# A depthwise convolution of 31 taps in four column tiles, with its input shifted by DMA through DRAM

## What was changed

The 128 channels of a chunk are cut into four parts b of 32. DMA stores u of a chunk to DRAM (uds) and loads it back four times, as u4: the partitions 32s to 32s+31 hold the 32 channels of part b, shifted by s columns. A 128x32 matrix then holds four taps of 32 channels, and eight of them (m) cover 32 taps, the last with weight zero. Each goes to 32 partitions of the bank, so that a convolution is 32 matmuls with 128 rows and 32 columns of weights, the part b changing from one to the next. Per block SyncE issues 4 stores and 16 loads, ahead of the second store of x2s. GpSimd builds the smaller matrices in four operations instead of eight. The counters ms0 to ms3 and mso of GpSimd become one.

```diff
+    convp = din("convp", [128, 4 * 4 * 8])
+    uds = nc.dram_tensor("uds", [4, 128, 542], BF16, kind="Internal").ap()
...
-    diag = at("diag", HID, [128, 124, 128], BF16)
+    diag = at("diag", HID, [128, 4, 32, 32], BF16)
+    u4 = at("u4", HID + 8192, [128, 4, 4, 540], BF16)
+    cwp = at("cwp", HID + 25472, [128, 128], F32)
+    emask = at("emask", HID + 25984, [128, 32], BF16)
...
+        def store_u(g, c):
+            e.wait_ge(*W("u", g, c))
+            e.dma_start(out=uds[c], in_=u[:, c, :]).then_inc(*Dm("u_out%d" % c, g))
+
+        def load_u4(g, c):
+            e.wait_ge(*W("u_out%d" % c, g))
+            if g:
+                e.wait_ge(*W("cv_ps", g - 1, c))
+            elif c == 0:
+                e.wait_ge(*W("diag", 0))
+            for s in range(4):
+                n = 539 if s == 3 else 540
+                e.dma_start(out=u4[32 * s:32 * s + 32, c, :, 0:n], in_=uds[c].rearrange("(b p) x -> p b x", p=32)[:, :, s:s + n]).then_inc(*Dm("u4_in%d" % c, g))
+
+        def shift_u(g):
+            store_u(g, 0)
+            store_u(g, 1)
+            load_u4(g, 0)
+            store_u(g, 2)
+            load_u4(g, 1)
+            store_u(g, 3)
+            load_u4(g, 2)
+            load_u4(g, 3)
...
                 store_x2(g - 1, 0)
+            shift_u(g)
+            if g:
                 store_x2(g - 1, 1)
...
+        const(e.memset(u4[:, :, :, 539:540], 0.0))
+        for s in range(4):
+            const(e.tensor_copy(out=emask[32 * s:32 * s + 32, :], in_=ident_b[32 * s:32 * s + 32, 32 * s:32 * s + 32]))
         e.wait_ge(*W("c_cw"))
         for c in range(4):
-            for b0, nb in ((0, 16), (16, 15)):
-                k0 = 31 * c + b0
-                e.tensor_tensor(out=diag[:, k0:k0 + nb, :], in0=ident_b[:].unsqueeze(1).to_broadcast([128, nb, 128]),
-                                in1=cw[:, c, b0:b0 + nb].unsqueeze(2).to_broadcast([128, nb, 128]), op=ALU.mult).then_inc(*N("diag", c, b0))
+            e.tensor_tensor(out=diag[:, c, :, :], in0=emask[:].unsqueeze(1).to_broadcast([128, 32, 32]),
+                            in1=cwp[:, 32 * c:32 * c + 32].unsqueeze(2).to_broadcast([128, 32, 32]), op=ALU.mult).then_inc(*N("diag", c))
...
         def conv(g, c):
             bk = bank(("cv", g, c), "z", g, c)
-            e.wait_ge(*W("u", g, c))
-            for j in range(31):
-                if g == 0 and j in (0, 16):
-                    e.wait_ge(*W("diag", c, j))
-                ins = e.matmul(bk[:], lhsT=diag[:, 31 * c + j, :], rhs=u[:, c, j:j + 512], start=(j == 0), stop=(j == 30))
+            if g == 0:
+                e.wait_ge(*W("diag", c))
+            e.wait_ge(*W("u4_in%d" % c, g))
+            for m in range(8):
+                for b in range(4):
+                    ins = e.matmul(bk[32 * b:32 * b + 32, :], lhsT=diag[:, c, 8 * b + m, :], rhs=u4[:, c, b, 4 * m:4 * m + 512], start=(m == 0), stop=(m == 7))
             ins.then_inc(*N("cv_ps", g, c))
             B.drop(("cv", g, c))
```

More of the change, by code:

```diff
@@ L297, in sync @@
         e.dma_start(out=cw[:].rearrange("p c j -> p (c j)"), in_=convw).then_inc(*Dm("c_cw"))
+        e.dma_start(out=cwp[:], in_=convp).then_inc(*Dm("c_cw"))
+        def store_u(g, c):
[19 more added lines that the diff above has]
+            load_u4(g, 3)
         e.wait_ge(*W("w_ca"))
@@ L416, in rstd @@
             e.wait_ge(*sig)
-            e.tensor_scalar(out=ss[:r, n, i:i + 1], in0=ss[:r, n, i:i + 1], scalar1=1.0 / D, scalar2=EPS, op0=ALU.mult, op1=ALU.add).then_inc(*N("ms%d" % n, i))
-            e.wait_ge(*W("ms%d" % n, i))
+            e.tensor_scalar(out=ss[:r, n, i:i + 1], in0=ss[:r, n, i:i + 1], scalar1=1.0 / D, scalar2=EPS, op0=ALU.mult, op1=ALU.add).then_inc(*N("ms", n, i))
+            e.wait_ge(*W("ms", n, i))
             e.tensor_tensor(out=ss[:r, n, i:i + 1], in0=ss[:r, n, i:i + 1], in1=mhalf[:r, 0:1], op=ALU.pow).then_inc(*N("rs%d" % n, i))
@@ L460, in rstd_o @@
             e.wait_ge(*W("sso", i))
-            e.tensor_scalar(out=sso[:, i, :], in0=sso[:, i, :], scalar1=1.0 / 128, scalar2=EPS, op0=ALU.mult, op1=ALU.add).then_inc(*N("mso", i))
-            e.wait_ge(*W("mso", i))
+            e.tensor_scalar(out=sso[:, i, :], in0=sso[:, i, :], scalar1=1.0 / 128, scalar2=EPS, op0=ALU.mult, op1=ALU.add).then_inc(*N("ms", "o", i))
+            e.wait_ge(*W("ms", "o", i))
             e.tensor_tensor(out=sso[:, i, :], in0=sso[:, i, :], in1=mhalf[:, 0:4], op=ALU.pow).then_inc(*N("rso", i))
@@ L1744 @@
     cw = np.ascontiguousarray(np.asarray(conv_dw[0], np.float32).reshape(31, 4, 128).transpose(2, 1, 0)).reshape(128, 124)
-    shared = dict(w_in=f(w_in[0]), w_out=f(w_out[0]), wg=f(w_ffn_gate[0]), wu=f(w_ffn_up[0]), wd=f(w_ffn_down[0]),
+    taps = np.zeros((32, 512), np.float32)
+    taps[:31] = np.asarray(conv_dw[0], np.float32).reshape(31, 512)
+    cwp = np.ascontiguousarray(taps.reshape(8, 4, 4, 4, 32).transpose(1, 4, 2, 3, 0)).reshape(128, 128)
+    shared = dict(convp=cwp, w_in=f(w_in[0]), w_out=f(w_out[0]), wg=f(w_ffn_gate[0]), wu=f(w_ffn_up[0]), wd=f(w_ffn_down[0]),
                   wpg=f(w_ple_gate[0]), wpp=f(w_ple_proj[0]), vecs=vecs, convw=cw, nfin=f(norm_final).reshape(1, D))
```

## The computation

```python
proj = xn @ w_in.astype(f32)
# q, fg, iv, og: the recurrence (4 heads of 128); ca, cg: the convolution module
u = ca * jax.nn.sigmoid(cg)
u_full = jnp.concatenate([buf0.astype(f32), u], axis=1)
z = lax.conv_general_dilated(u_full, conv_dw.astype(f32)[:, None, :], window_strides=(1,),
                             padding='VALID', dimension_numbers=('NWC', 'WIO', 'NWC'),
                             feature_group_count=MIX_B) + conv_dw_bias.astype(f32)
mu = jnp.mean(z, axis=-1, keepdims=True)
var = jnp.mean(jnp.square(z - mu), axis=-1, keepdims=True)
z = (z - mu) * lax.rsqrt(var + EPS) * conv_ln_gain.astype(f32) + conv_ln_bias.astype(f32)
o_b = jax.nn.silu(z)
```

## The kernel as it stood

| | |
|---|---|
| time, median of 3 | 1077.72 us (1077.03 to 1077.82) |
| profiled execution | 1078.24 us, span of its slowest core 1076.2 us |
| PE busy | 991.1 us (92%) |
| DVE, ACT, POOL busy | 456.2, 395.5, 202.1 us |
| convolution matmuls (L617) | 496, 114.7 us, 390 ns each, ends modelled |
| of the chain that ended last | PE 79%, DVE 8%, issue 5%; L617 6% |
| mean granted clock | 0.97 |

### Its profile

One profiled execution on the slowest core, in us unless ns is written; L12 is line 12 of the kernel. 1 busy time (PEld: TensorE's weight loads), 2 busy tenths in 40 slices (PEclk: granted clock), 3 DMA queues, 4 the chain that ended last, 5 costly groups with the idle time before them and its releaser, 6 DMA issues.

```text
span 1076.2 us, 16765 instructions; the slowest of 8 cores (1066.5 to 1076.2 us)
## 1 busy us (share of the span) xinstructions
PE 991.1 (92%) x5531; PEld 502.3 (47%) x5531; DVE 456.2 (42%) x694; ACT 395.5 (37%) x679; POOL 202.1 (19%) x300
## 2 busy tenths in 40 slices
PE   3989898989878998889989899999999999999995
PEld 1445444534444454434435646455555444444442
DVE  2075337542844256546893112121221344444444
ACT  3464455544554454433214111111112333333333
POOL 5912310231004100312221200000000122111221
PEclk9999999999988998989999999999999999999998
DMA  9971024102310139518521796505052121222211
GB/s 179 165 129 41 1 103 119 55 1 98 102 46 2 35 119 198 152 38 171 144 84 50 104 171 98 79 1 79 1 79 84 44 79 62 71 82 84 84 53 49
DMA packets 59195, 89.73 MB, mean 83 GB/s; under 512 B 2843, under 2 KB 42331, under 8 KB 59097
## 3 DMA queue, kind: packets, MB, share of 16 engines
q0 software_dynamic: 28400, 29.40, 19.5%
q1 hardware_dynamic: 30713, 59.28, 17.3%
HBM read 92.96 MB, written 25.95 MB: 110 GB/s over the span
## 4 chain that ended last, share of the span: by engine, by line
PE 79%; DVE 8%; issue 5%; ACT 3%; DMA 3%; POOL 1%; DVEq 0%; ACTq 0%; POOLq 0%; SPq 0%
PE pg L722 26%; PE pg L906 15%; PE pg L586 11%; PE pg L617 6%; PE pg L931 5%; PE pg L701 5%; PE pg L584 3%; DVE L L1360 2%; DMA slot<-wu 2%; PE pg L939 1%; ACT xtok L958 1%; PE pt L571 1%; DVE ctmp L1536 1%; DVE V L1461 1%; PE pg L657 1%
## 5 line engine op out<-in xcount | busy, mean ns | idle before, releaser
L722 PE MATMUL pg<-xn2T,slot 128*128 128x512 bf16 (+1 forms) x1600 | 293.8, 345 | 5.3 <-DMA slot<-wu 5.2
L722 PEld LDWEIGHTS pg<-xn2T,slot 128*128 128x128 bf16 x1600 | 156.7, 99 | 138.2 <-issue 15.5
L906 PE MATMUL pg<-wdn,hid 128*128 128x512 bf16 (+1 forms) x748 | 166.5, 379 | 0.0
L1522 DVE TENSOR_TENSOR hid<-hid,pg 128x512 bf16<-128x512 bf16 (+1 forms) x110 | 65.2, 594 | 216.9 <-PE pg L722 214.1
L958 ACT ACTIVATE hid<-pg 128x512 bf16<-128x512 f32 (+1 forms) x110 | 57.4, 522 | 250.1 <-PE pg L722 250.0
L586 PE MATMUL pg<-xnT,win 128*128 128x512 bf16 x512 | 121.4, 396 | 4.3 <-DVE lnB L1421 2.8
L617 PE MATMUL pg<-u,diag 128*128 128x512 bf16 x496 | 114.7, 390 | 0.3 <-issue 0.3
L906 PEld LDWEIGHTS pg<-wdn,hid 128*128 128x128 bf16 (+1 forms) x748 | 73.0, 99 | 84.3 <-issue 0.4
L586 PEld LDWEIGHTS pg<-xnT,win 128*128 128x128 bf16 x512 | 51.3, 101 | 68.9 <-issue 14.7
L617 PEld LDWEIGHTS pg<-u,diag 128*128 128x128 bf16 x496 | 48.8, 100 | 60.9 <-issue 7.2
L931 PE MATMUL pg<-wpgs,xn3T 128*128 128x512 bf16 (+1 forms) x272 | 64.3, 379 | 3.0 <-DVE xn3T L1652 3.0
(11 more groups left out here) (210 smaller groups left out, 1102.7 us busy)
## 6 DMA issues: line engine op xcount, KB each, us to landing
hst<-xp SPq DMA_DIRECT2D x16, 512.0 KB, 8.0
h1s<-hst SPq DMA_DIRECT2D x16, 512.0 KB, 3.9
hd<-h1s SPq DMA_DIRECT2D x16, 512.0 KB, 4.2
yp<-yb SPq DMA_DIRECT2D x16, 512.0 KB, 2.9
xst<-xp SPq DMA_DIRECT2D x13, 512.0 KB, 4.6
win<-w_in POOLq DMA_DIRECT2D x6, 1024.0 KB, 19.0
slot<-wg POOLq DMA_DIRECT2D x5, 1024.0 KB, 14.3
slot<-wu POOLq DMA_DIRECT2D x5, 1024.0 KB, 21.5
```

The lines of the kernel that those rows point to most:

```text
L722: ins = e.matmul(bk[:, :cn], lhsT=w[:, k, 128 * n:128 * n + 128], rhs=xn2T[:, k, c0:c0 + cn], start=(k == 0), stop=(k == 7))
L906: ins = e.matmul(bk[:r, :], lhsT=hid[:, k, tok(i)], rhs=wd[:, k, 512 * half:512 * half + 512], start=(k == 0), stop=(k == 21))
L1522: e.tensor_tensor(out=h_, in0=h_, in1=B.at(("ff", k_, 1))[:, :cn], op=ALU.mult).then_inc(*N("hid", k_))
```

## Timing with the edit

Run time went up by 1.1%.

The changed kernel took 1089.88 us in the median of four executions (the lowest 1086.19 us) against 1077.38 us before: 1.0106 times the time of before, 95% interval 1.007 to 1.0142, so about 11 us slower where 10 us faster were forecast. (In one execution, of 1221.46 us, four of the eight cores had a clock of 0.79; it is in the median and not in the ratio.) The profiled execution took 1087.73 us, its slowest core 1085.8 us.

The account below looks back on a forecast made before the run. The prediction took the convolutions between the recurrence's vector work, and the waits around them, as the bound: -17 us from four blocks, +8 for the clock, -9, rounded a little further down to 1067 us, range 1052 to 1080.

Parts of the forecast that it names:

- The tiles' gain: Convolutions on TensorE: four column tiles stream at once, so one takes 1.8 to 3 us instead of 6.9 us.
- The strongest danger that the prediction named: Column tiles sharing all 128 rows do not overlap, a convolution stays at 7.1 us or more: 1081 us; slower 0.19.
- Only a part of a convolution's saving counted: Each block: first and third save idle time, second about 1.5 us; statistics begin 4.3 us earlier, 17 us in four.
- The 8 us to be given back: Output tiles and first projections lose about 2 us a block at the low clock, 8 us in all.
- the second term: The +8 us in -17 + 8, for the lower clock in output tiles and first projections.
- it delays the x2s store by 2 or 3 us, which the wait ahead of qk should absorb: DMA detour in each block: x2s store, for which ScalarE already waits until 172.37, comes 2 or 3 us later, absorbed.
- under the projection of v: The detour's DMA was claimed to lie under the projection of v.
- The clock: With 10 us less matmul work, TensorE's clock stays low until the next block's projections have run some us: 8 us.

## Review

### Why the prediction was wrong

The main cause of the outcome is that the second store of x2s stands in SyncE's queue behind the detour (four stores of u and sixteen shifted loads, with the waits between them), and ScalarE's exponentials of the decays wait for that store, because they write the memory that it reads. With that memory no longer shared, so that the wait is gone, and all of the detour's DMA left in place and in order, the kernel took 1071.64 us (0.995 of before) instead of 1089.88 us (1.0106). With the four stores of u and then this store moved ahead of the loads it took 1075.52 us (0.9977). With no detour at all, and so with a wrong convolution, it took 1068.3 us (0.9899). Of the 22 us between 1.0106 and 0.9899, 17 go with this one wait.

**The tiles' gain was forecast right.** The prediction said that four column tiles stream at once, that a convolution falls from 6.9 us to between 1.8 and 3 us, and that only 17 us of this count, less 8 for a lower clock: 9 us. Measured, 32 matmuls take 1.91 us where 31 took 6.87 us, or 60 ns for one instead of 222 ns. With the tiles alone, reading u from SBUF without a detour, the kernel took 1068.3 us, 10.2 us below the 1078.52 us of before beside it. The Trainium skill, "TensorEngine Tiling (Array Packing)", section "Theoretical Speedup", gives up to 4 times for a small dimension of 32 or less; 222 / 60 = 3.7 agrees with it. The strongest danger that the prediction named, that tiles over all 128 rows do not overlap, did not come about.

**Only a part of a convolution's saving counted, as said.** The convolutions' busy time fell by 75 us (114.7 to 39.7 us). The forecast was that each block becomes 4.3 us shorter between its first convolution and the LayerNorm sums, 17 us in four, because the first and the third convolution end in front of waits and the fourth is held by the head norms. With the tiles alone these stretches became 4.5, 4.0, 4.0 and 6.4 us shorter, 18.9 us in all (39.5, 42.0, 47.6 and 33.3 us instead of 44.0, 46.0, 51.6 and 39.7). Behind the fourth convolution the sums now wait 3.7 us for VectorE's ctok, which follows the head norms. The 8 us to be given back, 2 in each block, were also found, but in other places: 2.2, 0 and 1.3 us between the sums of a block and the next block's first convolution, and 4.4 us behind the start of the FFN (631.9 us to the end instead of 627.5, median core). That the second term came out so close is in part luck: it is not 2 us a block but nothing in one and 4.4 us behind the last, where part of it is a longer wait for weights (below).

**The step that failed: "it delays the x2s store by 2 or 3 us, which the wait ahead of qk should absorb".** The prediction knew the wait (ScalarE idle until 172.37 for that store) and put the delay at a quarter of what it was: 10.4 us. In block 1 of the slowest core the store is issued 9 us later against the first convolution (4.6 us behind it, 4.4 us ahead before) and takes 5.3 us to land instead of 3.9 (168.40 to 172.3). Together that is the 10.4 us: the exponential starts 10.0 us behind the first convolution instead of 0.4 us ahead of it. There was room for 6.5 us of it in the kernel before: the first X was ready at 173.0, and VectorE read it at 179.46. The rest, 3.9 us, is most of what was measured: qk's transposes begin 12.5 us behind the start of the first convolution instead of 8.1 us. In the median core the stretch from there to the LayerNorm sums is 48.3 us with the wait and 42.4 without it, and blocks 2 and 3 lose 4.8 and 2.1 us to it in the same way (52.6 against 47.8, 35.0 against 32.9). Two things were not counted. The queue issues in order and waits in order: the last store of u, whose data was ready at 169.3, went out at 173.24, behind the loads of two chunks; the next loads waited until 175.42 for the third store, and the last four until 178.25 for the fourth. And a load costs the queue about half a microsecond to issue: the first four took 1.99 us. The Trainium skill, "DMA: Bandwidth & Descriptors", section "Anatomy of one DMA — SWDGE (gpsimd) path", says of another path (GpSimd's) that a semaphore wait happens on the issuing sequencer before dispatch; SyncE's timeline shows the same here, with the store of x2s ready at 171.57 and issued at 180.65.

**A second cost: block 0.** The prediction laid the detour under the projection of v. In block 0 it does not fit there. In the kernel before, the first convolution began 64.9 us into the span. In the changed kernel the output weights are still being loaded then (their two loads landed at 65.8 and 75.0 us). SyncE's queue and TensorE, block 0 of the changed kernel:

```profile
54.03 2.04 SPq L308 DMA_DIRECT2D uds<-u  x2
62.57 2.60 SPq L318 DMA_DIRECT2D u<-uds  x4
...
74.81 3.60 PE L652 MATMUL pg<-u,diag 128*32 128x512 bf16 x32 [9.64 <-DMA u<-uds]
```

The store of the first chunk, issued at 54.03 us, was waited for until 62.57, its loads then took 2.60 us to issue, and the convolution began at 74.81 us, when they had landed. This is the 9.6 us of idle time of L652 on the page. Not all of it counts, because qk is waited for behind this convolution too: the LayerNorm sums of block 0 begin at 109.3 us with the detour and at 104.6 without it, 4.7 us later. With all stores ahead of all loads the wait here is longer, 12.0 us on the slowest core, and the sums begin at 112.2; leaving out the detour in block 0 alone took that kernel from 0.9977 to 0.9916 of before, 6.6 us.

**The costs and the gain do not add up plainly.** The detour alone, under convolutions of full size, costs 28 us, and the tiles alone save 10; both together cost 11, not 18. At the start of the FFN in the median core the difference is smaller: the detour costs 21.3 us there under full convolutions (466.3 against 445.0) and 18.1 us under the tiles (447.0 against 428.9). Which waits hide these few microseconds was not looked into.

**Why the slowest core lost more than the median.** The median core ends at 1073.6 us against 1072.5 before, and the slowest at 1085.8 against 1076.2. The same is seen ahead of the FFN: it starts 2.0 us later in the median core (447.0 against 445.0) and 9.4 us later in the slowest (455.3 against 445.9). The waits of ScalarE, three in all, on the slowest core and on the fastest of the changed kernel, columns total us, times, longest:

```profile
ACT X L993 <- DMA x2s<-x2st: 51.1, 3, 19.8
```

```profile
ACT X L993 <- DMA x2s<-x2st: 44.9, 3, 15.2
```

These waits account for 6 of the 11 us by which the two cores are apart at the start of the FFN (455.3 and 444.0). On the slowest core the longest is in block 3: the store was issued at 416.25 us, between the loads of the FFN's first weights (415.6 and 416.6 us), and took 8.3 us to land. With the wait removed, the last core starts the FFN 2.4 us behind the median (437.2 against 434.8), where it was 8.3 us. The wait is not all of it: with the tiles alone, which have no detour, the last core is 5.6 us behind the median as well (434.5 against 428.9).

**The clock.** The prediction took 8 us off for it. The mean granted clock did fall, from 0.97 to 0.94 with the tiles alone and 0.93 with the change, and its price was not isolated. It is not what made the kernel slower: at 0.931 to 0.946 the kernel with the stores moved ahead of the loads is faster than before, and the one with the detour but full convolutions, at 0.96, is the slowest of all. Some of the gain is given back behind the blocks: with the tiles alone the median core starts the FFN 16.1 us earlier and ends 11.7 us earlier (1060.8 against 1072.5). One place of that is seen on the same core (core 3), where TensorE waits for the third pair of the FFN's weights. In the kernel before it waits 2.7 us and then runs at the full clock (columns: stretch and length in us; busy us of PE, PEld, DVE, ACT and POOL; granted clock, DMA share, GB/s):

```profile
612.00:615.00 3.00, 2.52 (x12) 1.20 (x13) 0.00 (x0) 0.53 (x1) 0.18 (x1) 1.00 1.09 155
615.00:617.00 2.00, 2.00 (x11) 0.88 (x9) 0.69 (x1) 0.06 (x1) 0.00 (x0) 1.00 1.10 174
```

With the tiles alone it waits 4.1 us, until 606.3, and the clock behind the wait is at its low level:

```profile
606.00:608.00 2.00, 1.71 (x5) 0.62 (x6) 0.00 (x0) 0.00 (x0) 0.00 (x0) 0.50 1.09 179
608.00:610.00 2.00, 2.00 (x6) 0.69 (x5) 0.00 (x0) 0.04 (x1) 0.00 (x0) 0.50 0.98 151
610.00:612.00 2.00, 2.00 (x8) 0.83 (x7) 0.00 (x0) 0.56 (x1) 0.00 (x0) 0.71 1.12 188
612.00:615.00 3.00, 3.00 (x16) 1.35 (x15) 0.69 (x1) 0.60 (x1) 0.00 (x0) 1.00 1.06 170
```

By these clocks the three low stretches lose about 2.6 us of work (an estimate: 1.0, 1.0 and 0.6), beside the 1.4 us by which the wait itself is longer. Another place is the start of the FFN on the same core, before and with the tiles alone, where the same estimate gives 1.5 us:

```profile
443.00:452.00 9.00, 9.00 (x46) 4.05 (x45) 2.69 (x9) 4.07 (x7) 1.56 (x4) 1.00 0.26 80
```

```profile
434.00:442.00 8.00, 8.00 (x31) 3.27 (x30) 1.76 (x6) 1.71 (x3) 1.12 (x2) 0.81 0.79 234
```

The low clock behind the wait for weights is not particular to the tiles: core 2 of the kernel before waits 5.1 us at that place and has a clock of 0.59 over the next 4 us.

### What to carry to other kernels

Before a DMA is put into a queue, list what stands behind it in program order and who waits for that: here the dear part was not the new transfers but an old store that they held back. Stores that are ready should be issued before loads that wait for a round trip, and two tiles that share memory tie an engine to a store's landing; when a change frees memory, it can pay to move one of them: here that bought back 17 us, where the tiles by themselves gain 10. A round trip through DRAM can be hidden only where a stretch of other work lies between producer and user, and the first block of a pipeline often has none.

### What was new about the hardware

Four column tiles of 128 rows by 32 columns, issued one after the other into the four quarters of one PSUM bank with an accumulation of eight each, ran at 60 ns a matmul of 512 columns against 222 ns for full ones, 3.7 times as fast, with weights of 128x32 loaded for each (97 ns in the trace, as long as those of 128x128, and overlapped). I had allowed for as little as 2.3 times. A small store of 135.5 KB to DRAM landed 3.4 to 5.1 us after its issue in block 1 of the slowest core, and 8.4 to 10.4 us after it beside the weight loads of block 0; one of 512 KB (x2s) took 3.2 us in the median of the kernel before, and its second half of a block 5.3, 6.1 and 8.3 us in the changed kernel, issued behind the detour's loads. What was under way beside a store said more about its time than its size.
